# The front of a two-block network: transfers on one queue, a separate context norm, interleaved first products

**Profiler page.** The page is one execution under the profiler, slowest core; times in us unless marked ns, Lnnn a source line. Parts: engine busy times, 40 slices in busy tenths (PEclk is TensorE's granted clock), DMA queues, the critical chain, the costliest instruction groups (busy, mean ns, idle before and its releaser), DMA issues. The chain is left out here.

```text
span 2186.6 us, 28923 instructions
## 1 busy us (share of the span) xinstructions
PE 1980.4 (91%) x11326; PEld 1494.7 (68%) x11326; DVE 980.9 (45%) x1379; ACT 702.4 (32%) x1090; POOL 337.0 (15%) x266
## 2 busy tenths in 40 slices
PE   5988996978886999878899999999999889999999
PEld 2766865322225788667888888888777778888887
DVE  3431434211115577767354444433588445444333
ACT  2431332211113444444433222222642644222222
POOL 1323211111013334144231000000200001000000
PEclk9999997989998999989999999999999999999999
DMA  9137115999992122210002222222222012322221
GB/s 352 49 124 260 42 58 224 398 423 426 417 390 84 59 87 95 88 40 22 2 30 96 97 96 96 96 97 97 87 77 78 1 49 91 102 96 96 96 97 49
DMA packets 64277, 287.55 MB, mean 132 GB/s; under 512 B 10248, under 2 KB 11560, under 8 KB 54840
## 3 DMA queue, kind: packets, MB, share of 16 engines
q1 hardware_dynamic: 55376, 271.15, 33.8%
q0 software_dynamic: 6256, 11.03, 1.3%
q10 hardware_dynamic: 2552, 4.05, 0.5%
HBM read 285.10 MB, written 14.71 MB: 137 GB/s over the span
## 5 line engine op out<-in xcount | busy, mean ns | idle before, releaser
L314 PE MATMUL ps<-t_hhi,t_whi 128*128 128x512 f32 x768 | 301.4, 392 | 3.1 <-POOL t_wlo L2696 1.6
L316 PE MATMUL ps<-t_hlo,t_whi 128*128 128x512 f32 x768 | 298.9, 389 | 0.0
L315 PE MATMUL ps<-t_hhi,t_wlo 128*128 128x512 f32 x768 | 298.8, 389 | 0.0
L2493 DVE TENSOR_TENSOR t_wlo<-ring,t_whi 128x1024 fp32r<-128x1024 f32 x132 | 164.0, 1243 | 243.5 <-ACT t_whi L2489 243.5
L2489 ACT ACTIVATE t_whi<-ring 128x1024 fp32r<-128x1024 f32 x132 | 139.3, 1056 | 315.5 <-PE ps L316 315.5
L1292 PE MATMUL ps<-w_up,hgT 128*64 128x512 f32 x576 | 147.4, 665 | 44.1 <-DMA w_up<-experts 43.8
L314 PEld LDWEIGHTS ps<-t_hhi,t_whi 128*128 128x128 f32 x768 | 144.1, 188 | 37.5 <-DVE t_hlo L2760 3.7
L315 PEld LDWEIGHTS ps<-t_hhi,t_wlo 128*128 128x128 f32 x768 | 144.2, 188 | 30.4 <-issue 1.0
L316 PEld LDWEIGHTS ps<-t_hlo,t_whi 128*128 128x128 f32 x768 | 144.1, 188 | 30.0
L314 PE MATMUL ps<-t_ahi,t_whi 128*128 128x512 f32 x352 | 136.9, 389 | 0.0
L315 PE MATMUL ps<-t_ahi,t_wlo 128*128 128x512 f32 x352 | 136.9, 389 | 0.0
(11 more groups left out here) (565 smaller groups left out, 3718.7 us busy)
## 6 DMA issues: line engine op xcount, KB each, us to landing
ring<-stream SPq DMA_DIRECT2D x276, 512.0 KB, 3.3
w_up<-experts SPq DMA_DIRECT2D x36, 2048.0 KB, 17.7
mix<-experts SPq DMA_DIRECT2D x18, 1024.0 KB, 19.2
hn<-experts SPq DMA_DIRECT2D x18, 1024.0 KB, 20.3
yrow<-y_dram SPq DMA_DIRECT2D x4, 1024.0 KB, 8.6
tab<-table POOLq DMA_DIRECT2D x1, 2528.5 KB, 12.3
res<-xT ACTq DMA_DIRECT2D x1, 2048.0 KB, 18.5
h_dram<-mix SPq DMA_DIRECT2D x4, 512.0 KB, 10.2
```

The costliest lines, as they stand in the source:

```text
L314: pe.matmul(out, w_hi, a_hi, start=start, stop=False)
L315: pe.matmul(out, w_lo, a_hi, start=False, stop=False)
L316: return pe.matmul(out, w_hi, a_lo, start=False, stop=stop)
L2493: ve.tensor_tensor(w_lo[:, j % 2, :], ring[:, (B0 + j) % SLOTS, :], w_hi[:, j % 2, :].bitcast(F32), ALU.subtract).then_inc(blocks_done, 1)
```

**Old kernel.**

| | before |
|---|---|
| time, median of 3 runs | 2188.2 us |
| span of the profiled execution | 2186.6 us |
| TensorE products, busy | 1980.4 us (91%) |
| VectorE, busy | 980.9 us (45%) |
| ScalarE, busy | 702.4 us (32%) |
| GpSimd, busy | 337.0 us (15%) |
| mean transfer rate | 132 GB/s |
| mean granted TensorE clock | 0.955 |

**Reference program.**

```python
def rmsnorm(x, g):
    y = xf * lax.rsqrt(jnp.mean(xf * xf, axis=-1, keepdims=True) + EPS)
    return (y * g).astype(x.dtype)

def modulate(h, shift, scale):
    return h * (1.0 + scale) + shift
...
    proj = h @ w_in
    q, k, v, g, a_low, p = jnp.split(proj, [OFF_K, OFF_V, OFF_G, OFF_A, OFF_P], axis=-1)
    q, k, v = split_heads_qkv(q, k, v)
    la_f, la_b = log_decay(a_low, w_dec, b_dec)
```

**Patch.** The sync queue now carries, in one order, blocks 0 to 15, the small weights, blocks 16 and 17, the context, blocks 18 and 19, the table, and the rest of the stream; ScalarE's queue keeps the parameters, the table's first columns and x. The context's sum of squares leaves its place after x's sum: its squares are taken between the roundings of h, its sum stands on TensorE after the sixth of eight k steps of h's products, and its root, reciprocal and scalings follow with their own semaphores. GpSimd splits the query blocks as soon as they are there. For each k the decay product of h and the products of both query blocks follow one another, where before each block ran through all eight k. VectorE copies the second modulation row before it makes the rest of the decay weights.

```diff
@@ -360,6 +360,7 @@
         cs_zero, cs_ready, squared, summed, root, row_kept, mod_turned, mod_ready, gready = (
             sem(n) for n in ("cs_zero", "cs_ready", "squared", "summed", "root", "row_kept", "mod_turned", "mod_ready",
                              "gready"))
+        c_squared, c_summed, c_root = (sem(n) for n in ("c_squared", "c_summed", "c_root"))
         h_scaled, h_rounded, h_split, c_scaled, c_rounded, c_split = (
             sem(n) for n in ("h_scaled", "h_rounded", "h_split", "c_scaled", "c_rounded", "c_split"))
         wd_zero, wd_in, wa_rounded, wa_split, w_rounded, w_split = (
@@ -374,6 +375,12 @@
         with nc.Block() as block:
             @block.sync
             def _(sp):
+                load_blocks(sp, AQ)
+                sp.dma_start(sml[:, :], small).then_inc(sml_in, 16)
+                load_blocks(sp, AQ + 2)
+                sp.dma_start(hctx[:, :, :], ctxT.rearrange("(k p) t -> p k t", p=P)).then_inc(c_in, 16)
+                load_blocks(sp, AQ + 4)
+                sp.dma_start(tab[:, FIRST:], table[:, FIRST:]).then_inc(tab_in, 16)
                 load_blocks(sp, STREAM["out"].start + SLOTS)
 
             @block.gpsimd
@@ -382,14 +389,10 @@
                 pool.wait_ge(wd_zero, 1)
                 pool.dma_start(wd[0:16, 0:256], wdec[0]).then_inc(wd_in, 16)
                 pool.dma_start(wd[16:32, 256:512], wdec[1]).then_inc(wd_in, 16)
-                pool.wait_ge(block_in[SLOTS - 1], 16)
-                pool.dma_start(tab[:, FIRST:], table[:, FIRST:]).then_inc(tab_in, 16)
                 for n, b in enumerate(ORDER):
                     s = b % SLOTS
                     if n >= 2:
                         pool.wait_ge(blocks_done, ORDER[n - 2] + 1)
-                    else:
-                        pool.wait_ge(row_kept, 2)
                     pool.wait_ge(block_in[s], 16 * (b // SLOTS + 1))
                     pool.tensor_copy(w_hi[:, n % 2, :], ring[:, s, :]).then_inc(w_rounded, 1)
                     pool.wait_ge(w_rounded, n + 1)
@@ -414,10 +417,7 @@
                 mod_rows(pe, 0, range(KT), 0)
                 for k in range(KT):
                     pe.wait_ge(squared, k + 1)
-                    pe.matmul(ps[:, 6, :], ones, sq_x[:, k, :], start=k == 0, stop=k == KT - 1)
-                for k in range(KT):
-                    pe.wait_ge(squared, KT + k + 1)
-                    m = pe.matmul(ps[:, 7, 0:CTX], ones, sq_c[:, k, :], start=k == 0, stop=k == KT - 1)
+                    m = pe.matmul(ps[:, 6, :], ones, sq_x[:, k, :], start=k == 0, stop=k == KT - 1)
                 m.then_inc(summed, 1)
                 mod_rows(pe, KT, range(KT), 2)
                 for i in range(2):
@@ -425,20 +425,28 @@
                     mod_columns(pe, row1[:, i, :], 4 + i).then_inc(mod_turned, 1)
 
 
-                pe.wait_ge(root, 2)
+                pe.wait_ge(root, 1)
                 pe.wait_ge(wa_split, 1)
                 for k in range(KT):
                     pe.wait_ge(h_split, k + 1)
                     m = three(pe, ps[0:32, 6, :], wa_hi[:, k, :], wa_lo[:, k, :], h_hi[:, k, :], h_lo[:, k, :],
                               k == 0, k == KT - 1)
-                m.then_inc(a_sum, 1)
-                for n in range(2):
-                    hi, lo = split_here(n)
-                    for k in range(KT):
+                    if k == KT - 1:
+                        m.then_inc(a_sum, 1)
+                    for n in range(2):
+                        if k == 0:
+                            split_here(n)
                         c = slice(k * P, (k + 1) * P)
-                        m = three(pe, ps[:, n, :], hi[:, c], lo[:, c], h_hi[:, k, :], h_lo[:, k, :],
-                                  k == 0, k == KT - 1)
-                    m.then_inc(blocks_done, 1)
+                        m = three(pe, ps[:, n, :], w_hi[:, n, c], ring_lo[:, ORDER[n] % SLOTS, c],
+                                  h_hi[:, k, :], h_lo[:, k, :], k == 0, k == KT - 1)
+                        if k == KT - 1:
+                            m.then_inc(blocks_done, 1)
+                    if k == 5:
+                        for kc in range(KT):
+                            pe.wait_ge(c_squared, kc + 1)
+                            m = pe.matmul(ps[:, 7, 0:CTX], ones, sq_c[:, kc, :], start=kc == 0, stop=kc == KT - 1)
+                        m.then_inc(c_summed, 1)
+                pe.wait_ge(c_root, 1)
                 for k in range(KT):
                     pe.wait_ge(c_split, k + 1)
                     m = three(pe, ps[0:32, 7, 0:CTX], wa_hi[:, k, :], wa_lo[:, k, :], c_hi[:, k, :], c_lo[:, k, :],
@@ -536,8 +544,6 @@
                 act.dma_start(par[:, :], params).then_inc(par_in, 16)
                 act.dma_start(tab[:, 0:FIRST], table[:, 0:FIRST]).then_inc(first_in, 16)
                 act.dma_start(res[:, :, :], xT.rearrange("(k p) t -> p k t", p=P)).then_inc(x_in, 16)
-                act.dma_start(hctx[:, :, :], ctxT.rearrange("(k p) t -> p k t", p=P)).then_inc(c_in, 16)
-                act.dma_start(sml[:, :], small).then_inc(sml_in, 16)
                 act.dma_start(ab8[:, :], heads8).then_inc(small_in, 16)
                 act.wait_ge(par_in, 16)
                 act.wait_ge(cs_zero, 1)
@@ -546,17 +552,20 @@
                 act.wait_ge(x_in, 16)
                 for k in range(KT):
                     act.activation(sq_x[:, k, :], res[:, k, :], ACT.Square).then_inc(squared, 1)
-                act.wait_ge(c_in, 16)
-                for k in range(KT):
-                    act.activation(sq_c[:, k, :], hctx[:, k, :], ACT.Square).then_inc(squared, 1)
+                act.wait_ge(root, 1)
+                act.activation(inv[:, 0:T], inv[:, 0:T], ACT.Sqrt).then_inc(root, 1)
                 act.wait_ge(sml_in, 16)
                 act.activation(wa_hi[:, :, :], sml[:, SMALL["wa"]].rearrange("p (k n) -> p k n", k=KT), ACT.Copy
                                ).then_inc(wa_rounded, 1)
-                act.wait_ge(root, 2)
-                act.activation(inv[:, :], inv[:, :], ACT.Sqrt).then_inc(root, 1)
                 for k in range(KT):
                     act.wait_ge(h_scaled, k + 1)
                     act.activation(h_hi[:, k, :], hn[:, k, :], ACT.Identity, bias=mod[:, k, 0:1]).then_inc(h_rounded, 1)
+                    if 1 <= k < 5:
+                        act.wait_ge(c_in, 16)
+                        for kc in (2 * k - 2, 2 * k - 1):
+                            act.activation(sq_c[:, kc, :], hctx[:, kc, :], ACT.Square).then_inc(c_squared, 1)
+                act.wait_ge(c_root, 1)
+                act.activation(inv[:, T:TA], inv[:, T:TA], ACT.Sqrt).then_inc(c_root, 1)
                 for k in range(KT):
                     act.wait_ge(c_scaled, k + 1)
                     act.activation(c_hi[:, k, :], hctx[:, k, :], ACT.Identity, bias=mod[:, k, 1:2]
@@ -638,14 +647,13 @@
                 ve.tensor_copy(row1[:, 0, :].rearrange("p (a n) -> p a n", a=2), ps[:, 0:2, :]).then_inc(row_kept, 1)
                 ve.wait_ge(summed, 1)
                 ve.tensor_scalar(inv[:, 0:T], ps[:, 6, :], 1.0 / D, EPS, ALU.mult, ALU.add).then_inc(root, 1)
-                ve.tensor_scalar(inv[:, T:TA], ps[:, 7, 0:CTX], 1.0 / D, EPS, ALU.mult, ALU.add).then_inc(root, 1)
+                ve.wait_ge(root, 2)
+                ve.reciprocal(inv[:, 0:T], inv[:, 0:T]).then_inc(root, 1)
+                ve.wait_ge(blocks_done, 2 * KT)
+                ve.tensor_copy(row1[:, 1, :].rearrange("p (a n) -> p a n", a=2), ps[:, 2:4, :]).then_inc(row_kept, 1)
                 ve.wait_ge(wa_rounded, 1)
                 ve.tensor_tensor(wa_lo[:, :, :], sml[:, SMALL["wa"]].rearrange("p (k n) -> p k n", k=KT),
                                  wa_hi[:, :, :].bitcast(F32), ALU.subtract).then_inc(wa_split, 1)
-                ve.wait_ge(root, 3)
-                ve.reciprocal(inv[:, :], inv[:, :]).then_inc(root, 1)
-                ve.wait_ge(blocks_done, 2 * KT)
-                ve.tensor_copy(row1[:, 1, :].rearrange("p (a n) -> p a n", a=2), ps[:, 2:4, :]).then_inc(row_kept, 1)
 
                 def modulation(t, bank):
                     ve.wait_ge(mod_turned, t + 1)
@@ -659,7 +667,7 @@
                     ve.scalar_tensor_tensor(gscale[:, n, :], mod[:, 8:16, n], 1.0, par[:, PARAMS["norm1"]],
                                             ALU.add, ALU.mult).then_inc(gready, 1)
                 ve.wait_ge(gready, 2)
-                ve.wait_ge(root, 4)
+                ve.wait_ge(root, 3)
 
                 def scaled(dst, src, k, c, cols, done):
                     ve.scalar_tensor_tensor(dst[:, k, :], src[:, k, :], gscale[:, c, k:k + 1], inv[:, cols],
@@ -674,6 +682,11 @@
                         scaled(hn, res, k, 0, slice(0, T), h_scaled)
                     if k:
                         rest(h_lo, h_hi, hn, k - 1, 0, h_rounded, h_split)
+                ve.wait_ge(c_summed, 1)
+                ve.tensor_scalar(inv[:, T:TA], ps[:, 7, 0:CTX], 1.0 / D, EPS, ALU.mult, ALU.add).then_inc(c_root, 1)
```

(3 more changed lines are left out.)

**Estimate beforehand.** Bound by transfers until 25 us, then one chain from x to h's products. Gains of 4.7 and 2.7 us against a stretch 6.7 us longer put the decays about 0.7 us earlier: 2187.5 us, range 2183 to 2192.

**Outcome.** The edit hardly moved the run time (+0.32%).

The changed kernel takes 2193.49 us (median of 6 runs, 2191.0 to 2198.26), the kernel before 2188.27 us in the same comparison (6 runs, 2186.11 to 2188.92). The ratio is 1.0032, with a 95% interval of 1.002 to 1.0044: slower by 4 to 10 us. The ratio is worked out from all runs and is not the quotient of the two medians, which differ by 5.2 us.

A forecast was written before the change was run, and what follows sets the result against it.

The forecast's parts named there:

- Start of h's products: End of the front's chain: h's products were to start near 45.4 us instead of 52.79.
- its last 0.6 MB: End of x's transfer on ScalarE's queue: near 5 us, so x at about 23.4 us instead of 20.
- Its sum: Sum of x's squares on TensorE, 7.13 us: to end near 31 us instead of 35.7, 4.7 us won.
- the early splits: GpSimd's query splits: would leave h's first two scalings alone, 4.17 us becoming about 1.5, 2.7 us won.
- The stretch from h's products to the decays: From the start of h's products to the first decays: 23.8 us before, to grow by 6.7 us.
- the 4.4: Context norm behind its sum, before the decays: of about 12 us, some 4.4 stay uncovered.
- waits that the interleaving fills: Between h's rests, before the decays: interleaved products fill about 1.3 us of waits.
- the low clock: TensorE's half clock behind the modulation, after 52.79 us; without any, the time could be 2184 us.
- The way to a slower end that I named: TensorE idles before x lands, x's sum runs at half speed: about 2192 us; slower by over 0.2% had chance 0.2.
- the shift reaches the end: Behind the first decays: their start about 0.7 us earlier was to reach the kernel's end nearly whole.

**Why the prediction was wrong.**

I forecast 2187.5 us, in a range of 2183 to 2192, with the first decays 0.7 us earlier than before. The kernel took 2193.49 us, and the first decays started 3.64 us later.

**The main cause.** The context's sum of squares was put so late (after the sixth of eight steps of h's products) that the context's whole chain of root, reciprocal, eight scalings and rests ran with only about 4 us of products of h left for TensorE, and just there GpSimd split two weight blocks beside it. With the sum placed three steps earlier, and nothing else altered, the kernel took 2182.76 us instead of 2193.49, a ratio of 0.9971 to the kernel before in place of 1.0032. With the late sum kept but the two splits held back until the context was ready, it took 2187.91 us, a ratio of 1.0001. So the late place gives away the gain, and the meeting with the splits, with the lower clock that follows it, turns no change into a loss of 0.3%.

**Start of h's products: right in its size, in part by luck.** I forecast 45.4 us instead of 52.79; it was 44.95. Three terms were off and cancelled. x was there at about 22 us and not 23.4; my own terms, its last 0.6 MB in near 5 us from 17 us on, give 22, and 23.4 does not follow from them. Its sum ended 5.9 us earlier (29.7 instead of 35.6), not 4.7. The second eight modulation rows took 3.68 us instead of 7.26, since seven of their eight weight blocks had landed before they began and the last at 30.41 us; before, the last four landed one by one from 37.10 to 40.94 us, while the rows ran. This gain of 3.6 us I had not seen. And the early splits did not leave the first two scalings of h alone: these took 4.17 us again, because the query blocks had to wait for free slots (issued at 31.64 us) and were split at 36.4 to 43.6 us, and h's scalings had moved forward into the second split. The 2.7 us that I booked there were not won; the columns, modulation gains and scalings took 1.7 us longer in all.

**The stretch from h's products to the decays: the step that failed.** I let it grow by 6.7 us, to 30.5: 3.6 for the context's sum, 4.4 for the part of the context's chain that stays uncovered, less 1.3 for waits that the interleaving fills. It grew by 11.48, to 35.30. The term that failed is the 4.4: with the other two left as they were, it came to 9.2 us, and with the splits held back, where the stretch grew by 4.96, to 2.7. What I did count was sized well: from the sum's start to the decays I reckoned with 3.6 us for the sum and about 12 for the chain, and with the splits held back it measured 14.60 us. What I left out was the meeting with GpSimd. Before, the context's scalings were over at 67.3 us, and the first key split ran from 67.93 us, just behind them. After the change that split starts at nearly the same time, 67.13 us, but the context's scalings have moved to 66.35 us and later, beside it. The interleaving adds to this: the query blocks end within 0.7 us of each other, so the second key split follows at once, at 70.61 us in place of 73.37. Two scalings took 2.57 and 2.56 us instead of 0.47, and the run from the sum to the decays took 20.25 us, 5.65 more than without the meeting. I had the price of such a meeting in front of me (4.17 us for two scalings of h that take 0.74 each when alone) and used it only where the change seemed to remove it, not asking what GpSimd does at the time to which the context's scalings move.

**The lower clock behind the gap: not in the sum.** While TensorE waited for the context, busy 6.79 of 13 us from 67 to 80 us, the granted clock fell from 1.00 to 0.50, stayed there to 88 us, and the way from the first to the second decays took 22.13 us instead of 18.46. With fillers in the gaps the clock stayed at 1.00 and it took 18.43: the clock cost 3.7 us, half of the final delay. The Trainium skill, in "TensorE: Matmul & The Clock Gate", section "What's actually happening", describes a gate that gives the array 1.2 GHz when it has been idle and 2.4 GHz when busy; the trace agrees in the two levels, with a granted clock of 0.50 and 1.00. I had used the low clock only for the start of h's products, where both kernels have it, and as a risk for x's sum.

**The way to a slower end that I named was not the cause.** I feared a low clock in x's sum, since TensorE would idle before x landed. In the execution profiled after the change the sum took 7.13 us as before, and the granted clock was 1.00 from 22 to 29.7 us. The fear was not empty: in the profiled execution of the kernel with the context's sum three steps earlier, which has the same transfers, the clock fell to 0.50 inside x's sum, and the sum took 8.83 us. That costs 1.7 us; how often it happens is not shown.

**That the shift reaches the end: borne out, not shown.** 7.31 us at the second decays are 0.33%, and the kernel lost 0.32% (0.2 to 0.44). But the span of the profiled execution grew by 2.6 us only, and what single executions gain or lose behind the front, up to 5.6 us, is as large as the shift.

The balance: 7.84 us won before h's products, 11.48 lost between them and the decays, 3.67 lost to the second decays; together 7.31 us of delay.

**What to carry to other kernels.**

When a chain of small steps is moved to a later place, write down what TensorE still has to do behind that place and compare it with the chain's length; here about 4 us of work stood against about 12 us of chain, and starting the chain three steps earlier turned a loss of 0.3% into a gain of 0.3%. Then ask what the other engines do at the time to which the chain moves: here a split that had run just behind the context's scalings now ran beside them, and two products that ended together let a second split follow at once. A gap before a stretch of products is to be priced twice, once for itself and once for the clock behind it.

**What the runs showed of the hardware that I had not expected.**

- A VectorE scaling with two SBUF inputs that starts beside a GpSimd subtraction of 128x1024 lasted about as long as the subtraction: 2.57 and 2.56 us instead of 0.47, ending 0.3 us after it. A rest beside a cast of GpSimd took 1.04 and 1.25 us instead of 0.47.
- The modulation rows, 32 columns wide, ran at 0.115 us per instruction (3.68 us for 32) when seven of the eight blocks were there at their start, and took twice as long (7.26 us) before, when they came in time with the transfers.
- The granted clock fell after different things. In the changed kernel it fell from 1.00 to 0.50 in a gap of 3.07 us and stayed there to 88 us, through 8 us in which TensorE was busy for 7.75. With the splits held back it fell at 75 to 76 us, though TensorE had been busy 5.5 of the 8 us before and no gap was longer than 0.84 us. With the context's sum three steps earlier it fell at 24 to 25 us, when x's sum had been running without a gap since 22.96 us, behind a gap of 1.89.
